# Nine of eleven feed-forward down units as seven block products instead of eight

### Which function is being tuned?

```python
def swiglu(h, w_gate, w_up, w_down):
    return (jax.nn.silu(h @ w_gate) * (h @ w_up)) @ w_down

def first_block(x, mem, ...):
    for l in range(DEPTH):
        x = x + 0.5 * swiglu(rms_norm(x, ffn1_norm[l]), ffn1_w_gate[l], ffn1_w_up[l], ffn1_w_down[l])
        x = x + hybrid_mixer(...)
        x = x + memory_cross_attention(...)
        x = x + 0.5 * swiglu(rms_norm(x, ffn2_norm[l]), ffn2_w_gate[l], ffn2_w_up[l], ffn2_w_down[l])
    return rms_norm(x, final_norm)

def second_block(x, ...):
    for l in range(DEPTH):
        x = x + swiglu_half(rmsnorm(x, g_ffn1[l]), w1_ffn1[l], w3_ffn1[l], w2_ffn1[l])
        ...
        x = x + swiglu_half(rmsnorm(x, g_ffn2[l]), w1_ffn2[l], w3_ffn2[l], w2_ffn2[l])
    return rmsnorm(x, g_final)
```

### What does the change do?

For nine of the eleven down units of a part, the eight products are replaced by seven block products of the Strassen kind. With the two halves of the 256 rows and the two halves of tokens and columns as a 2 x 2 block matrix each, every block product multiplies one block of the activations, or a sum or difference of two, by one such block of the weights, in three matmuls (high and low parts as before). Each of the seven has a bank of its own (0 to 3 and 5 to 7) that is held over the nine units; at the end VectorE adds and subtracts the banks into the residual in twelve operations. The gate and up products go tile by tile through the one bank that is left (bank 4, G): ScalarE copies each tile out, and GpSimd adds its halves and scales. Between two tiles TensorE runs five or six of the unit's 21 block matmuls. GpSimd also makes the sums of weight blocks from the loaded unit; ScalarE and VectorE split those, and the sums of activation blocks, into parts. The gate and up weights of a step are now loaded as a gate unit and an up unit (all 1,024 rows of 256 columns) instead of two units that hold half the rows of both. The tenth and eleventh down units stay as they were.

```diff
+BLOCKED = FF_STEPS - 2
+BLOCKS = ((3, 0, 0, 0), (4, 0, 1, 1), (2, 1, 0, 2), (1, 1, 1, 3), (0, 1, 2, 5), (5, 2, 0, 6), (6, 2, 1, 7))
+CHUNKS = (0, 5, 10, 15, 21)
+FLUSH = ((0, 0, 0, 0), (0, 2, 1, 0), (1, 1, 1, 0), (1, 3, 0, 0), (2, 0, 1, 1), (2, 3, 1, 4), (3, 1, 0, 3), (3, 0, 0, 5),
+         (5, 2, 1, 2), (5, 3, 1, 6), (6, 0, 0, 8), (7, 3, 1, 10))
...
+        tiles_out = xn[:, :, :].rearrange("p t (h c) -> p (t h) c", h=2)
+        block_sum = arena[:, 10240:12800].rearrange("p (q c) -> p q c", q=5)
+        first_blocks = [rounded[:, a:a + 1024].rearrange("p (q c) -> p q c", q=2) for a in (12800, 13824)]
+        third_blocks = [rounded[:, a:a + 1024].rearrange("p (q c) -> p q c", q=2) for a in (14848, 15872)]
+        act_sum = arena[:, 4096:5888]
+        act_slots = act_sum.rearrange("p (t s c) -> p t s c", t=2, s=7)
+        act_parts = act_slots[:, :, 0:7:6, :]
+        blk_hi, blk_lo = (rounded[:, a:a + 896] for a in (5888, 6784))
         x_gained = arena[:, 2048 + 6 * 1024:2048 + 8 * 1024].rearrange("p (t d) -> p t d", t=TB)
...
+                def sums(j, c=0):
+                    n, s = BLOCKED * f + j + c, slot_of(b, l, off + 4 + 3 * j)
+                    pool.wait_ge(raw_loaded[s], 32 * (use(b, l, off + 4 + 3 * j, c) - (s < 2)))
...
+                    pool.tensor_tensor(block_sum[:, 0, :], raw[:, s, 1, :], raw[:, s, 2, :], ALU.add).then_inc(block_summed, 1)
+                    pool.tensor_tensor(block_sum[:, 1:3, :], raw[:, s, 2:4, :], raw[:, s, 0:2, :], ALU.subtract).then_inc(block_summed, 1)
...
+                    v = raw[:, s].rearrange("p (k h) c -> p k h c", k=2)
+                    pool.tensor_tensor(block_sum[:, 3:5, :], v[:, :, 0, :], v[:, :, 1, :], ALU.add).then_inc(block_read, 1)
...
+                def gate(stp, first=False):
...
+                    v = tiles_out[:, 0:2, :].rearrange("p n (v c) -> p n v c", v=2)
+                    pool.tensor_tensor(silu_g[:, :, :], v[:, :, 0, :], v[:, :, 1, :], ALU.add).then_inc(halves_added, 1)
...
+                    pool.tensor_tensor(silu_g[:, :, :], silu_g[:, :, :], rms_row.unsqueeze(1).broadcast_to([P, 2, SEQ]), ALU.mult).then_inc(gate_scaled, 1)
...
+                def up(stp, k, first=False, last=False):
...
+                    pool.wait_ge(tile_out, 4 * (WIDE * f + stp - 1) + 3 + k)
+                    pool.tensor_tensor(prod[:, k, :], tiles_out[:, 2 + k, 0:SEQ], tiles_out[:, 2 + k, SEQ:2 * SEQ], ALU.add).then_inc(halves_added, 1)
+                    pool.wait_ge(halves_added, 3 * (WIDE * f + stp - 1) + 2 + k)
+                    pool.tensor_tensor(prod[:, k, :], prod[:, k, :], rms_row, ALU.mult).then_inc(up_sum, 1)
...
+                def step_(j, c=0):
+                    up(j + c + 1, 1)
+                    sums(j + 1, c)
+                    gate(j + c + 2)
+                    up(j + c + 2, 0)
...
+                s = slot_of(b, l, off + FFN_UNITS - 2)
+                pool.wait_ge(hi_ready, unit(b, l, off + FFN_UNITS - 2) + 1)
+                pool.tensor_tensor(wlo[:, s, :, :], raw[:, s, :, :], whi[:, s, :, :].bitcast(F32), ALU.subtract).then_inc(ninth_lo, 1)
...
+                def block_hi(g, j, c=0):
+                    n, o = BLOCKED * f + j + c, off + 4 + 3 * j
+                    s = slot_of(b, l, o)
+                    if g == 0:
+                        act.wait_ge(raw_loaded[s], 32 * (use(b, l, o, c) - (s < 2)))
+                        if f or j:
+                            act.wait_ge(block_used, 2 * (n - 1) + 1)
+                        src = raw[:, s, 1:3, :]
...
+                        src = block_sum[:, 0:3, :]
...
+                        src = block_sum[:, 3:5, :]
+                    act.activation(blocks_of(b, l, o, g)[0], src, ACT.Copy).then_inc(block_hi_ready, 1)
...
+                def parts_hi(j, c=0):
+                    act.wait_ge(act_summed, BLOCKED * f + j + c + 1)
+                    if j:
+                        wait_unit(act, b, l, off + 1 + 3 * j, c)
+                    act.activation(blk_hi, act_sum[:, 6 * P:13 * P], ACT.Copy).then_inc(act_hi, 1)
+                def tile_evac(stp, i, bank=G):
+                    if i == 2:
+                        act.wait_ge(halves_added, 3 * (WIDE * f + stp - 2) + 2)
+                    elif i == 3:
+                        act.wait_ge(halves_added, 3 * (WIDE * f + stp - 2) + 3)
+                    act.activation(tiles_out[:, i, :], ps[:, bank, :], ACT.Copy).then_inc(tile_out, 1)
...
+                def step_(j, c=0, last=False):
+                    stp, g, u = j + c + 2, off + 5 + 3 * j, off + 6 + 3 * j
+                    full = 2 * ((WIDE - 1) * f + stp - 2)
+                    split_hi(b, l, u, c, units=2)
+                    act.wait_ge(tile_full, full + 1)
+                    act.wait_ge(halves_added, 3 * (WIDE * f + stp - 2) + 1)
+                    tile_evac(stp, 0)
+                    parts_hi(j + 1, c)
+                    block_hi(1, j + 1, c)
+                    wait_unit(act, b, l, g, c)
+                    tile_evac(stp, 1)
+                    split_hi(b, l, g + 3, c)
+                    block_hi(2, j + 1, c)
+                    act.wait_ge(tile_full, full + 2)
+                    tile_evac(stp, 2)
+                    silu(stp)
+                    if not last:
+                        block_hi(0, j + 2, c)
                     wait_unit(act, b, l, u, c)
+                    tile_evac(stp, 3)
...
+            def tile(b, l, off, c, j, bank=G):
+                hi, lo = (half_units(m, slot_of(b, l, off))[:, :, j * P:(j + 1) * P] for m in (whi, wlo))
+                both = [hT[:, k].rearrange("p v t c -> p (v t c)") for k in range(KT)]
+                if j == 0:
+                    pe.wait_ge(hi_ready, unit(b, l, off, c) + 1)
+                for k in range(KT):
+                    pe.matmul(ps[:, bank, :], hi[:, k, :], both[k], start=k == 0, stop=False, skip_group_check=True)
+                if j == 0:
+                    wait_weights(b, l, off, c)
+                for k in range(KT):
+                    mm = pe.matmul(ps[:, bank, 0:SEQ], lo[:, k, :], both[k][:, 0:SEQ], start=False, stop=k == KT - 1, skip_group_check=True)
+                mm.then_inc(unit_done if j else tile_full, 1)
...
+                def blocks(j, c, chunk, first=False, last=False):
+                    o = off + 4 + 3 * j
+                    if chunk == 0:
+                        pe.wait_ge(act_lo, FF_STEPS * f + j + c + 1)
+                    for i in range(CHUNKS[chunk], CHUNKS[chunk + 1]):
+                        m, part = divmod(i, 3)
+                        at, g, q, bank = BLOCKS[m]
+                        hi, lo = blocks_of(b, l, o, g)
+                        if q == part == 0:
+                            pe.wait_ge(block_lo_ready if g else block_read, 2 * (BLOCKED * f + j + c) + (g or 2))
+                        if first and bank == G + 1 and part == 0:
+                            pe.wait_ge(tile_out, 4 * WIDE * f + 2)
+                        mm = pe.matmul(ps[:, bank, :], (blk_lo if part == 2 else blk_hi)[:, at * P:(at + 1) * P], (lo if part == 1 else hi)[:, q, :],
+                                       start=first and part == 0, stop=last and part == 2, skip_group_check=True)
+                        if i in (5, 14):
+                            mm.then_inc(block_used, 1)
+                    if chunk == 3:
+                        mm.then_inc(unit_done, 1)
...
+                def step_(j, c=0, first=False, last=False):
+                    g, out = off + 5 + 3 * j, 4 * (WIDE * f + j + c + 1)
+                    pe.wait_ge(tile_out, out)
+                    tile(b, l, g, c, 0)
+                    blocks(j, c, 3, first)
+                    pe.wait_ge(tile_out, out + 1)
+                    tile(b, l, g, c, 1)
+                    blocks(j + 1, c, 0, False, last)
+                    pe.wait_ge(tile_out, out + 2)
+                    tile(b, l, g + 1, c, 0)
+                    blocks(j + 1, c, 1, False, last)
+                    pe.wait_ge(tile_out, out + 3)
+                    tile(b, l, g + 1, c, 1)
+                    blocks(j + 1, c, 2, False, last)
...
+                def last_step():
+                    g, out = off + FFN_UNITS - 4, 4 * (WIDE * f + FF_STEPS - 2)
+                    pe.wait_ge(tile_out, out)
+                    tile(b, l, g, 0, 0)
+                    blocks(BLOCKED - 1, 0, 3, False, True)
+                    pe.wait_ge(tile_out, out + 1)
+                    tile(b, l, g, 0, 1)
+                    pe.wait_ge(flushed, len(FLUSH) * f + 2)
+                    tile(b, l, g + 1, 0, 0, ACC)
+                    pe.wait_ge(tile_out, out + 2)
+                    tile(b, l, g + 1, 0, 1)
...
-                def step_(off, c, step, gate_first=False):
-                    pe.wait_ge(up_sum, WIDE * f + step - 1)
-                    for k in range(2):
-                        wide_unit(b, l, off + k, c, 4 * k, k == 0, k == 1, gate_first and k == 1)
```

(156 more changed lines are left out.)

159 lines of the change are left out of this document (104 added, 55 removed).

### Where does the old version spend its time?

The page is one execution under the profiler, slowest core; times in us unless marked ns, Lnnn a source line. Parts: engine busy times, 40 slices in busy tenths (PEclk is TensorE's granted clock), DMA queues, the critical chain, the costliest instruction groups (busy, mean ns, idle before and its releaser), DMA issues.

```text
span 2332.8 us, 34527 instructions
## 1 busy us (share of the span) xinstructions
PE 2318.1 (99%) x13587; PEld 2000.9 (86%) x13587; DVE 1550.0 (66%) x1454; ACT 1194.5 (51%) x1207; POOL 17.6 (1%) x15
## 2 busy tenths in 40 slices
PE   9999999999999999999999999999999999999999
PEld 8888889888888898888888888888888888888887
DVE  6667866666666677666667666476667667467666
ACT  5446456544544565655445445655445445565444
POOL 0000010000000001000000000000000000000000
PEclk9999999999999999999999999999999999999999
DMA  8656544555556564536556565546565556555653
GB/s 297 195 188 179 158 145 154 179 191 191 187 190 197 174 186 148 177 129 216 191 180 228 187 195 191 162 149 209 192 192 188 188 193 194 180 163 170 200 188 118
DMA packets 330987, 428.02 MB, mean 183 GB/s; under 512 B 17608, under 2 KB 296400, under 8 KB 330640
## 3 DMA queue, kind: packets, MB, share of 16 engines
q1 hardware_dynamic: 324832, 412.73, 55.3%
q10 hardware_dynamic: 6064, 13.98, 1.7%
HBM read 425.61 MB, written 1.05 MB: 183 GB/s over the span
## 4 chain that ended last, share of the span: by engine, by line
PE 97%; DVE 2%; ACT 1%; DMA 0%; issue 0%; ACTq 0%; DVEq 0%
PE ps L1144 25%; PE ps L1030 18%; PE ps L1031 18%; PE ps L1032 18%; PE ps L1148 13%; PE ps L1043 1%; PE ps L1343 0%; DVE wlo L1710 0%; PE ps L1412 0%; PE ps L1422 0%; DMA xres<-in_x 0%; PE ps L1569 0%; PE ps L1383 0%; PE ps L1263 0%; ACT arena L888 0%
## 5 line engine op out<-in xcount | busy, mean ns | idle before, releaser
L1710 DVE TENSOR_TENSOR wlo<-raw,whi 128x2048 fp32r<-128x2048 f32 x390 | 892.9, 2291 | 495.9 <-ACT whi L518 495.4
L518 ACT ACTIVATE whi<-raw 128x2048 fp32r<-128x2048 f32 x392 | 746.6, 1906 | 592.7 <-PE ps L1032 364.7
L1144 PE MATMUL ps<-hT,whi 128*128 128x512 f32 x2560 | 610.8, 390 | 0.0
L1144 PEld LDWEIGHTS ps<-hT,whi 128*128 128x128 f32 x2560 | 474.9, 188 | 95.1
L1030 PE MATMUL ps<-whi,hT 128*128 128x512 f32 x920 | 368.7, 401 | 1.3 <-DVE hT L2232 1.1
L1032 PE MATMUL ps<-whi,hT 128*128 128x512 f32 x920 | 359.4, 391 | 0.0
L1031 PE MATMUL ps<-wlo,hT 128*128 128x512 f32 x920 | 358.7, 390 | 0.0
L1148 PEld LDWEIGHTS ps<-hT,wlo 128*128 128x128 f32 x2560 | 329.3, 191 | 13.1
L1148 PE MATMUL ps<-hT,wlo 128*128 128x256 f32 x2560 | 333.3, 283 | 0.0
L1030 PE MATMUL ps<-whi,aT_hi 128*128 128x512 f32 x640 | 250.0, 391 | 0.0
L1031 PE MATMUL ps<-wlo,aT_hi 128*128 128x512 f32 x640 | 249.9, 391 | 0.0
(11 more groups left out here) (299 smaller groups left out, 1906.0 us busy)
## 6 DMA issues: line engine op xcount, KB each, us to landing
raw<-in_w_ffn SPq DMA_DIRECT2D x264, 512.0 KB, 4.3
raw<-in_w_in SPq DMA_DIRECT2D x144, 512.0 KB, 4.8
raw<-in_ffn_w_down SPq DMA_DIRECT2D x88, 512.0 KB, 4.2
raw<-in_ffn_w_up SPq DMA_DIRECT2D x86, 512.0 KB, 4.0
raw<-in_ffn_w_gate SPq DMA_DIRECT2D x86, 512.0 KB, 4.9
raw<-in_w_out SPq DMA_DIRECT2D x32, 512.0 KB, 4.1
gain<-in_gains ACTq DMA_DIRECT2D x16, 512.0 KB
raw<-in_cross_wk SPq DMA_DIRECT2D x16, 512.0 KB, 4.4
```

What stands on the lines that cost most here:

```text
L518: act.activation(whi[:, s, :, 0:cols], raw[:, s, :, 0:cols], ACT.Copy).then_inc(hi_ready, 1)
L1144: pe.matmul(ps[:, G + n, :], whi[:, s, k, n * P:(n + 1) * P], both[k], start=first and k == 0, stop=False, skip_group_check=True)
L1710: dve.tensor_tensor(wlo[:, s, :, 0:cols], raw[:, s, :, 0:cols], whi[:, s, :, 0:cols].bitcast(F32), ALU.subtract).then_inc(lo_ready, 1)
```

### How fast was the old version?

| | |
|---|---|
| device time, median of 3 (lowest to highest) | 2333.63 us (2333.25 to 2333.65) |
| span of the profiled execution | 2332.8 us |
| TensorE matmuls (PE) busy | 2318.1 us, 99% |
| weight loads (PEld) busy | 2000.9 us, 86% |
| VectorE (DVE) busy | 1550.0 us, 66% |
| ScalarE (ACT) busy | 1194.5 us, 51% |
| GpSimd (POOL) busy | 17.6 us, 1% |
| chain that ended last | PE 97%, DVE 2%, ACT 1% |
| granted TensorE clock, mean | 0.999 |
| read from HBM | 425.61 MB, 183 GB/s over the span |

### What was expected?

The prediction took TensorE to bound the kernel everywhere: 2333.6 us, less 84 us for the matmuls that go, plus 4 us for starts and flushes, gives 2253 us, range 2244 to 2282.

### What happened to the run time?

The edit cost 20.8% of the run time.

The kernel became slower: 2819.80 us (median of 4, 2817.76 to 2821.18) against 2333.64 us, a ratio of 1.2084, 95% interval 1.2067 to 1.2101. That is 486 us more.

A forecast was written before the change was run, and what follows sets the result against it.

The forecast's parts named there:

- TensorE bounds the kernel, three matmuls go from each of 72 units: Whole kernel: TensorE busy 2318 of 2333 us; each of 72 down units goes from 24 matmuls to 21.
- A wide matmul costs 390 ns, so 84 us are saved and a step goes from 30.9 to 29.7 us: Down units: three 512-column matmuls less at 0.390 us each, 1.17 us per unit, 84 us over 72 units.
- The other engines have about 11, 11 and 12 us of work per step and are far below the step: Feed-forward steps: ScalarE near 11 us, VectorE about 11, GpSimd about 12, all far below TensorE's 29.7 us.
- The chain takes some 10 us against 15 us of matmuls: From the last up tile through GpSimd, VectorE and ScalarE to the next blocks: some 10 us, against 15 us of matmuls.
- The tight place is the single bank: Gate and up tiles: each 0.6 us copy out must fit while five or six block matmuls (1.95 to 2.3 us) run.
- 4 us in all for the starts and flushes of the eight parts: Starts and flushes of the eight feed-forward parts: an allowance of 4 us in all, added to the time.
- Slower by late copies, 2422 us: ScalarE late at tile copies: TensorE waits 288 x 0.60 = 173 us, giving 2422 us; chance of slower 0.07.

### Why was the prediction wrong?

The forecast was 2253 us (2244 to 2282), faster with a chance of 0.90; the kernel took 2819.8 us. The main cause of the slowdown: VectorE's operations with two SBUF inputs and GpSimd's operations that read SBUF exclude each other, and the change gives the pair 21.6 us of work in a step for which TensorE needs 16.0 us. With the order of the change, which lets GpSimd's sums of weight blocks into the middle of the chain of the activations, the step is 23.4 us in the median; before it was 16.57. Shown by runs: when the weight sums are replaced by fills that hardly read (8 columns are summed, the rest is set to a constant), the kernel takes 2369.0 us instead of 2819.8; when the fills hold GpSimd about as long as the sums did (5.8 us of 6.5), 2421.8; when all of GpSimd's work in the step hardly reads, 2326.3 (one execution); when the whole work is kept, the weight sums begin only behind VectorE's sums of activation blocks, and TensorE no longer waits for a weight sum that it does not need yet, 2717.1, with VectorE or GpSimd under way in 21.6 us of a step of 21.8.

The Trainium skill says the same in "SBUF — State Buffer", section "Who interferes with whom": a VectorE instruction with two SBUF inputs contends with a GpSimd instruction that reads SBUF, not with one that only writes it. The traces agree in both halves: a 16-column sum on GpSimd took 2.35 us beside a VectorE split of 2.29 us and 0.39 us elsewhere, and fills left VectorE's sums at 0.29 and 0.42 us. A fill is another operation than a sum, too, and all of VectorE's operations in a step have two SBUF inputs; no run here tells the reading from the kind of operation, or tries VectorE with one input.

The steps of the prediction, one by one:

- *TensorE bounds the kernel, three matmuls go from each of 72 units.* Right of the kernel before, and 216 matmuls did go; but after the change TensorE stands waiting for VectorE for 318 us, and bounds the kernel no longer.
- *A wide matmul costs 390 ns, so 84 us are saved and a step goes from 30.9 to 29.7 us.* Wrong. The 390 ns are how long one matmul is under way, not how far apart two of them are. In the timeline before, the matmuls of a down unit start every 0.23 us:

```profile
1161.69 0.40 PE L1030 MATMUL ps<-whi,aT_hi 128*128 128x512 f32 x1
...
1161.93 0.40 PE L1031 MATMUL ps<-wlo,aT_hi 128*128 128x512 f32 x1
...
1162.16 0.39 PE L1032 MATMUL ps<-whi,aT_lo 128*128 128x512 f32 x1
```

  The 216 matmuls were worth 49 us (216 x 0.228). A step was 16.57 us, not 30.9. The page had the sign of it: the busy times of TensorE's groups add up to far more than its 2318 us, and 88 steps of 30.9 us would be 2719 us, more than the whole kernel took.
- *The other engines have about 11, 11 and 12 us of work per step and are far below the step.* This is the step that made the forecast fail. The sizes were about right, but the argument treated the engines as independent: VectorE's and GpSimd's shares do not lie side by side but one behind the other, and together, at 21.6 us, they are over the 16.0 us that TensorE needs. Nor would TensorE's step have been the 29.7 us that they were held against.
- *The chain takes some 10 us against 15 us of matmuls.* In the step that was measured it takes 12.8 us, from the end of the second up tile to the first matmul that needs its activations, against 8.1 us of other matmuls. Both halves were off by the two errors above: the cover by the price of a matmul, the chain by the products and sums that wait for GpSimd. With the weight sums replaced by fills that hardly read, the chain takes 8.0 us and the cover is 8.1, just enough.
- *The tight place is the single bank.* Not so: TensorE waits 11.1 us in all for the copies of tiles in the kernel after, and 318.4 us for VectorE's low parts.
- *4 us in all for the starts and flushes of the eight parts.* Too little: even with all of GpSimd's work in a step hardly reading, the kernel is only 7 us faster than before, so 42 of the 49 us are lost, 4.3 us in each of the parts that were compared (see below).
- *Slower by late copies, 2422 us.* The other side came, by another way, and the price was far too small. That two engines could shut each other out was not among the ways.

Of the 484 us by which the span grew, TensorE's idle time is 345 (360.2 - 14.7). Its busy time grew by 139 where 216 matmuls less should have taken 49 off, a difference of 188 us. An estimate puts some 145 of them to the lower clock, which was 0.50 behind the wait that was looked at and 0.924 over the span: in the run whose weight sums hardly read the clock was 0.995, no wait was longer than 2.6 us, and the busy time, 2312.2 us, still lay 43 us above 2318.1 - 49. What these 43 us are was not taken apart.

Left open: where the rest of the saving goes. From the transposes of one part's activations to those of the next, where two parts follow directly, 184.7 us passed before, 244.7 in the mean after the change, 189.3 with weight sums that hardly read and 182.9 with all of GpSimd's work so. The 27 matmuls that a part has less should have saved 6.1 us. So about 10.7 and 4.3 us per part go elsewhere in the last two. Some 2 us of the former are the steps themselves (16.25 us in place of 16.0, eight times); waits of 1.5 us for the first copies and 2.1 us for the first activation parts are seen in it as well; the rest was not taken apart.

### What carries over to other kernels?

Price a matmul by the distance between two starts in the timeline, never by its mean duration, and see whether the groups' busy times add up to more than the engine's; the cover for everything else shrinks by the same factor. Before work moves to GpSimd, add its reading operations to VectorE's two-input operations as if they were one engine, and compare the sum with the step; order can win only what lies above that sum (103 us here). A semaphore that two producers raise makes a consumer wait for both: with the sums moved out of the way, that kept the kernel at 2850.9 us instead of 2717.1.

### What did the runs show of the hardware that was not expected?

- GpSimd's fill goes by elements, not bytes: 1008 float32 columns took 938 ns, 1984 bytes 1748 ns, 0.93 and 0.88 ns each. Its sums of two inputs took 2.5 to 2.65 ns per column in the mean of the kernel after the change, waits for VectorE included; one of 1024 columns that began with VectorE idle took 2.39 us.
- An idle 4.6 us on TensorE was followed by a granted clock of 0.50 for 4.45 us. In the run with weight sums that hardly read, a wait of 0.9 us inside a step left it at 1.00 in the stretch behind it.
